# Branch outputs copied by two engines, the spatial-gating product kept in PSUM, and row sums moved: five edits around waits of a six-layer mixer program

## The chip, the cores and the metric

The program runs on one core of a Trainium2 chip, in one launch. Times are device microseconds (us) of that core. The median of three runs of the kernel before is 2889.35 us (2886.4 to 2897.89).

## The reference

Two blocks work on a sequence of 256 tokens with 1024 features. The first block has two layers: an FFN at half weight, a mixer of four branches, an FFN. The second has four layers: a mixer (differential attention, HGRN2, chunked spatial gating, differential attention), a cross attention to a memory of 256 rows, an FFN. All is float32. What matters here:

```python
# first block, mixer: four branches, each with its own projection and gate
merged = (g[:, :, 0] * p_conf + g[:, :, 1] * p_sc
          + g[:, :, 2] * p_swa + g[:, :, 3] * p_fox)
x = x + merged @ w_out[l]

def chunked_sgu(h, w_in, w_out, vnorm_g, w_s, b_s):       # second block, third layer
    u, v = jnp.split(jax.nn.gelu(h @ w_in, approximate=False), 2, axis=-1)
    v = rmsnorm(v, vnorm_g)
    ...
    mixed = jnp.einsum('gts,bnsgc->bntgc', w, v) + b_s.T[None, None, :, :, None]
    return (u * mixed.reshape(B, S, SG_WIDTH)) @ w_out
```

Every `rmsnorm` needs, for each token, the sum of the squares of its 1024 features.

## The kernel before

**Weights.** All weights are cut into 459 units of 1 MB (128 x 2048 float32), in the order of their use. SP loads them into a ring of five slots (line 384) as TensorE frees them. ScalarE rounds each unit to a high part (`wh<-raw`, line 1095) and GpSimd takes the rest as a low part (`wl`, line 399); both work on the unit four ahead of the one that TensorE uses. In ScalarE's code this is `step()`: it stands at the head of what ScalarE does for a unit, so all else that ScalarE does for that unit stands behind the rounding of the unit four later, and that one waits for its load. A product is three matmuls (lines 450 to 452: low x high, high x low, high x high), so activations too are kept as a high and a low part (`ah`/`al`, `mh`/`ml`, `soh`/`sol` and so on): ScalarE writes the high part, VectorE the low part, in pieces, and TensorE starts on the first piece. A unit is 48 matmuls.

**PSUM.** There are four banks `G` of 512 columns for units, and two tiles `S` of 1024 columns, used in turn. `s_bank` makes TensorE wait until the last user of a tile has said that it is done, by the semaphore named there.

**Engines.** Each engine has its own program, written out by hand in the order of its work; semaphores join them. Nothing is scheduled.

**Row sums.** At the head of a stage ScalarE squares the input (line 1153), VectorE adds the squares (line 1782), and TensorE sums them over partitions with a matrix of ones (`row_sums`, lines 533 and 536). ScalarE's square root (line 1168) and VectorE's reciprocal and Newton step (lines 1790 to 1797) give the factor; each unit's result is multiplied by it when it is copied out (line 1832 and others). TensorE does not wait for the factor: units run on unscaled input. Most stages put the row sums behind two units; the differential attention (`diff`) puts them behind one, then a unit of keys, then a unit of values, then the first scores (line 823), which need queries and keys copied out.

**The mixer of four branches (`mix1`, twice).** `branch_part(k)` runs over 20 units: for each branch two gate units, one output unit ("out", k = 2, 7, 12, 17), two gate units. Between the parts stand the four groups of the two attentions (`attention`, `BETWEEN`): scores into an `S` tile, softmax on VectorE and ScalarE, transposes (line 663), copies of the transposed probabilities by VectorE (`pt`, line 2000), the product with the values (line 674). An out unit fills both `S` tiles; VectorE copies the four 512-column pieces to `pb` (line 2128), and the next scores (line 780 and following) wait for their tile. A gate's bank is scaled by VectorE, put through a sigmoid by ScalarE (line 1350) and multiplied by its piece of `pb` and summed (`combine`, lines 2147 to 2155). `low_of(shaped, 0)` makes the low part that out unit k = 7 needs; it is called in `between(0)`, behind the softmax and the scaling of gate 5, and the flag behind it (line 2237) frees an `S` tile.

**The spatial gating (`sgu`).** Two groups of matmuls (line 1006) fill the two `S` tiles. For each, VectorE multiplies by a gain into `stm` in SBUF (line 2687), adds the bias there (line 2690) and multiplies by `su` into `full` (line 2692). Then ScalarE makes the four high pieces (`cut(soh)`, line 1190), VectorE the four low ones (line 1696), and TensorE starts the output units.

**Memory sums.** In one FFN of the first block, eight matmuls (line 524) sum the squares of the memory behind unit 13.

## Time and profile before

| | |
|---|---|
| median of three runs | 2889.35 us |
| profiled execution, its own time | 2891.89 us |
| its span, first to last instruction | 2890.1 us |
| TensorE matmul busy | 2822.5 us (98%), 24180 instructions |
| ScalarE / VectorE / GpSimd busy | 1325.5 / 1072.8 / 2109.6 us |
| mean granted TensorE clock | 0.984 |
| HBM read | 490.05 MB, 171 GB/s over the span |
| chain that ended last: TensorE's share | 87% |

TensorE does nearly all of the span. The granted clock is the share of TensorE's full clock (2.4 GHz) that it had; its two levels are 1.0 and 0.5 (1.2 GHz), so a mean between them says for how much of a stretch the lower one held. A unit's time is read from the distance of the copies that follow each unit.

### The profile page before, as it was taken

To read this page: it belongs to the slowest core of one execution; us is meant where nothing else is said; L and a number is where in the kernel's file an instruction comes from. 1 tells how busy PE (TensorE), PEld (TensorE's weight loads), DVE (VectorE), ACT (ScalarE), POOL (GpSimd) and SP (SyncE) were. 2 spreads that over 40 slices of the span, in tenths; PEclk is the share of its full clock that TensorE was granted. 3 is DMA by queue.
4 is the path that set the end of the run, shared out by engine and by line. 5 is a ranking of instruction groups with operands and counts; after the bars stand their busy time and mean duration, and the time that the engine had idled before them with its cause. 6 is when DMAs were issued, how large, how long until landed. Compare 5 with 4: busy or idle time off the path is not lost.

```text
span 2890.1 us, 55885 instructions
## 1 busy us (share of the span) xinstructions
PE 2822.5 (98%) x24180; PEld 2772.7 (96%) x24180; DVE 1072.8 (37%) x1883; ACT 1325.5 (46%) x1476; POOL 2109.6 (73%) x462
## 2 busy tenths in 40 slices
PE   8999999999999999999999999999999999999998
PEld 8999889999998899999999998999999999999998
DVE  4327543313165443335343145333124331353331
ACT  5344534344345454345443475443354443454442
POOL 6787557878876568866778883659886588767785
PEclk9999999999999899999999999999999999999999
DMA  8964335555554255544445552445554455544453
GB/s 231 215 206 154 130 132 185 195 190 190 192 181 160 103 191 189 185 169 148 170 165 199 191 175 74 161 150 199 192 203 148 146 192 199 179 146 161 175 191 116
DMA packets 74197, 496.88 MB, mean 172 GB/s; under 512 B 8399, under 2 KB 13135, under 8 KB 14968
## 3 DMA queue, kind: packets, MB, share of 16 engines
q1 hardware_dynamic: 68344, 485.88, 47.0%
q10 hardware_dynamic: 5632, 7.62, 2.4%
q8 instruction: 191, 3.13, 0.4%
q14 instruction: 30, 0.25, 0.0%
HBM read 490.05 MB, written 3.41 MB: 171 GB/s over the span
## 4 chain that ended last, share of the span: by engine, by line
PE 87%; issue 3%; POOL 3%; DVE 3%; DMA 2%; ACT 2%; SPq 0%; POOLq 0%; DVEq 0%
PE G L450 21%; PE G L451 21%; PE G L452 21%; PE S L450 5%; PE S L451 5%; PE S L452 5%; POOL wl L399 3%; DMA raw<-w_units 2%; PE G L674 1%; PE S L1024 1%; ACT wh L1095 1%; PE S L823 0%; PE G L846 0%; PE S L786 0%; PE S L533 0%
## 5 line engine op out<-in xcount | busy, mean ns | idle before, releaser
L399 POOL TENSOR_TENSOR wl<-raw,wh 128x2048 fp32r<-128x2048 f32 x458 | 2109.4, 4618 | 751.2 <-ACT wh L1095 729.3
L1095 ACT ACTIVATE wh<-raw 128x2048 fp32r<-128x2048 f32 x456 | 873.9, 1918 | 1050.5 <-DMA raw<-w_units 1050.3
L450 PE MATMUL G<-ah,wl 128*128 128x256 f32 x4304 | 1210.4, 281 | 12.9 <-DVE wl L1742 8.9
L451 PE MATMUL G<-al,wh 128*128 128x256 f32 x4304 | 1201.8, 279 | 0.0
L452 PE MATMUL G<-ah,wh 128*128 128x256 f32 x4304 | 1201.0, 279 | 0.0
L450 PEld LDWEIGHTS G<-ah,wl 128*128 128x128 f32 x4304 | 820.3, 191 | 21.3 <-issue 15.6
L451 PEld LDWEIGHTS G<-al,wh 128*128 128x128 f32 x4304 | 818.5, 190 | 0.6
L452 PEld LDWEIGHTS G<-ah,wh 128*128 128x128 f32 x4304 | 818.0, 190 | 0.0
L450 PE MATMUL S<-gh,wl 128*128 128x256 f32 x1408 | 390.0, 277 | 2.2 <-POOL wl L399 2.2
L452 PE MATMUL S<-gh,wh 128*128 128x256 f32 x1408 | 389.9, 277 | 0.0
L451 PE MATMUL S<-gl,wh 128*128 128x256 f32 x1408 | 389.9, 277 | 0.0
L450 PEld LDWEIGHTS S<-gh,wl 128*128 128x128 f32 x1408 | 265.1, 188 | 2.6 <-issue 2.6
L452 PEld LDWEIGHTS S<-gh,wh 128*128 128x128 f32 x1408 | 264.5, 188 | 0.0
L451 PEld LDWEIGHTS S<-gl,wh 128*128 128x128 f32 x1408 | 264.4, 188 | 0.0
L1895 DVE TENSOR_TENSOR G<-G,root 128x512 f32<-128x512 f32 x88 | 61.5, 698 | 355.0 <-PE G L452 355.0
L1933 DVE SCALAR_TENSOR_TENSOR S<-S,x 128x512 f32<-128x512 f32 x28 | 19.6, 700 | 357.6 <-PE S L452 356.3
L1893 DVE TENSOR_TENSOR G<-G,root 128x512 f32<-128x512 f32 x88 | 61.4, 698 | 181.5 <-PE G L452 181.2
L450 PE MATMUL G<-mh,wl 128*128 128x256 f32 x384 | 108.8, 283 | 3.7 <-DVE ml L2094 3.1
L450 PE MATMUL G<-wh,al 128*128 128x256 f32 x384 | 107.1, 279 | 0.7 <-DVE ll L2536 0.7
L451 PE MATMUL G<-ml,wh 128*128 128x256 f32 x384 | 107.5, 280 | 0.0
L452 PE MATMUL G<-mh,wh 128*128 128x256 f32 x384 | 107.5, 280 | 0.0
L452 PE MATMUL G<-wh,ah 128*128 128x256 f32 x384 | 106.7, 278 | 0.0
(369 smaller groups left out, 3790.3 us busy)
## 6 DMA issues: line engine op xcount, KB each, us to landing
raw<-w_units SPq DMA_DIRECT2D x459, 1024.0 KB, 4.8
bias<-tables ACTq DMA_DIRECT2D x24, 128.0 KB, 3.1
tables<-trow ACTq DMA_DIRECT2D x12, 192.0 KB, 9.1
con<-consts SPq DMA_DIRECT2D x1, 1056.0 KB, 16.4
x<-x_in SPq DMA_DIRECT2D x4, 256.0 KB, 5.6
raw<-w_units SPq DMA_DIRECT2D x4, 256.0 KB, 6.5
memx<-mem_in ACTq DMA_DIRECT2D x1, 1024.0 KB, 7.7
out<-full SPq DMA_DIRECT2D x4, 256.0 KB, 2.5
```

What stands on the lines that cost most here:

```text
L399: pool.tensor_tensor(wl[:, j * UW:(j + 1) * UW], raw[:, j * UW:(j + 1) * UW], wh[:, j * UW:(j + 1) * UW].bitcast(F32), ALU.subtract)\
L450: pe.matmul(out, sl, vh, start=start and k == 0, stop=False, **kw)
L451: pe.matmul(out, sh, vl, start=False, stop=False, **kw)
L452: ins = pe.matmul(out, sh, vh, start=False, stop=stop and k == len(parts) - 1, **kw)
L674: ins = pe.matmul(out, v_of(kc), pt[:, kc * 512 + n * P:kc * 512 + (n + 1) * P], start=kc == 0, stop=kc == nk // P - 1)
L1024: ins = pe.matmul(out[:, h * T:(h + 1) * T], qf[:, f * T + g * P:f * T + (g + 1) * P], kc[:, f * T:(f + 1) * T], start=dc == 0, stop=dc == 1)
L1095: act.activation(wh[:, j * UW:(j + 1) * UW], raw[:, j * UW:(j + 1) * UW], ACT.Copy)\
L1893: dve.tensor_tensor(pairs(gate), pairs(gate), along, ALU.mult).then_inc(scaled, 1)
L1895: dve.tensor_tensor(pairs(value), pairs(value), along, ALU.mult).then_inc(up_scaled, 1)
L1933: dve.scalar_tensor_tensor(xs if last else held[k], held[k], factor, xs, ALU.mult, ALU.add)\
```

## The change

Five edits, in the code's own order:

1. `norm_sums(memn)` is cut in two: four matmuls between the two halves of unit 13, four behind it.
2. The pieces of a branch output are copied by two engines: VectorE the first half of each `S` tile, ScalarE the second (semaphore `half_copied`). The scores' wait for the tile is now for both (`also`), and `combine` for an odd piece waits for ScalarE's copy.
3. In `diff`, the row sums stand behind two units.
4. In `mix1`, `low_of(shaped, 0)` and its flag move up behind `peak(0)`, ahead of `finish(0)`; in the last group the transposed probabilities are copied ahead of the `combine` of gate 14.
5. In `sgu`, the product stays in the `S` tiles through its three steps; ScalarE makes the high part in two pieces, one for each tile, and VectorE the low part in one piece for the first tile and four for the second.

```diff
             def s_bank(by, signals=1):
+                if sbank[0] - len(S) in also:
+                    pe.wait_ge(*also[sbank[0] - len(S)])
                 return bank(S, sbank, sfree, by, signals)
...
-                    outs = [s_bank(copied, 2), s_bank(copied, 2)]
+                    outs = [s_bank(copied), s_bank(copied)]
+                    for n in (2, 1):
+                        also[sbank[0] - n] = (half_copied, c.next(half_copied))
...
                     else:
-                        ins = features(G[(g0 + j) % 4], (n0 + j) % RING, ah, al,
-                                       halfway=(lambda: part(0)) if u == 1 else None)
+                        halfway = (lambda: part(0)) if u == 1 else None
+                        if memory and u == 13:
+                            sums = norm_sums_apart(memn)
+                            halfway = lambda: sums(0, KD // 2)
+                        ins = features(G[(g0 + j) % 4], (n0 + j) % RING, ah, al, halfway=halfway)
                     ins.then_inc(unit_done, 1)
                     if u == 1:
                         part(1)
+                    if memory and u == 13:
+                        sums(KD // 2, KD)
...
-                projection(1, copied, ah, al, acts_ready)
+                projection(2, copied, ah, al, acts_ready)
                 row_sums()
-                projection(1, copied, ah, al)
                 projection(1, copied, ah, al, kind="tokens")
...
                 def branch_part(k):
                     step()
                     if PARTS[k % 5] == "out":
-                        sbank[0] += 2
+                        if k > 5:
+                            act.wait_ge(gate_used, 12 * l + 4 * (k // 5))
+                        act.wait_ge(unit_done, unit[0])
+                        for q in (1, 3):
+                            act.activation(pb[:, q * 512:(q + 1) * 512], s_next()[:, 512:1024], ACT.Copy)\
+                                .then_inc(half_copied, c.one(half_copied))
                         return
...
-                sbank[0] += 2
                 step(2)
                 inputs_read[0] = unit[0]
-                cut(soh)
+                for n in range(2):
+                    tile = s_next()[:, :].rearrange("p (g t) -> p g t", t=P)
+                    act.wait_ge(full_ready, c.next(full_ready))
+                    act.activation(chunks(soh)[:, :, n * P:(n + 1) * P], tile, ACT.Copy)\
+                        .then_inc(acts_high, c.one(acts_high))
...
-                        for q in range(4):
-                            bank = s_next() if q % 2 == 0 else bank
-                            dve.tensor_copy(pb[:, q * 512:(q + 1) * 512],
-                                            bank[:, (q % 2) * 512:(q % 2 + 1) * 512])\
+                        for q in (0, 2):
+                            dve.tensor_copy(pb[:, q * 512:(q + 1) * 512], s_next()[:, 0:512])\
                                 .then_inc(copied, c.one(copied))
...
-                    if u > 1:
+                    if u > 1 and not merged_later:
                         combine(b, u)
...
                     dve.wait_ge(act_out, c.next(act_out))
+                    if u % 2:
+                        dve.wait_ge(half_copied, 8 * l + 2 * BRANCHES.index(b) + u // 2 + 1)
...
                     for k in range(*BETWEEN[g]):
-                        if k == 6:
-                            low_of(shaped, 0)
-                            dve.wait_ge(acts_ready, c.sofar(acts_ready))
-                            dve.memset(flag, 0.0).then_inc(mean_used, c.one(mean_used))
...
-                        branch_part(k)
+                        branch_part(k, k == BETWEEN[3][1] - 1)
...
                 peak(0)
+                low_of(shaped, 0)
+                dve.wait_ge(acts_ready, c.sofar(acts_ready))
+                dve.memset(flag, 0.0).then_inc(mean_used, c.one(mean_used))
                 for g in range(4):
                     finish(g)
                     between(g)
                     turned_copies(pt1, g % 2 + 1, 4)
+                    if g == 3:
+                        combine(BRANCHES[2], 3)
                     merge(g, 0)
...
                 for n in range(2):
                     dve.wait_ge(pe_to_vec, c.next(pe_to_vec))
-                    t = stm[:, n * D:(n + 1) * D]
+                    t = s_next()[:, :]
                     t3 = t.rearrange("p (g t) -> p g t", t=P)
-                    dve.tensor_tensor(t3, s_next()[:, :].rearrange("p (g t) -> p g t", t=P),
-                                           bc(pcol("vnorm", 0, 8), P), ALU.mult).then_inc(copied, c.one(copied))
-                    dve.wait_ge(copied, c.sofar(copied))
+                    tiles.append(t3)
+                    dve.tensor_tensor(t3, t3, bc(pcol("vnorm", 0, 8), P), ALU.mult).then_inc(vec_step, c.one(vec_step))
+                    dve.wait_ge(vec_step, c.sofar(vec_step))
                     dve.tensor_tensor(t, t, sbs[:, :], ALU.add).then_inc(vec_step, c.one(vec_step))
                     dve.wait_ge(vec_step, c.sofar(vec_step))
-                    dve.tensor_tensor(f3[:, :, n * P:(n + 1) * P], t3, u3[:, :, n * P:(n + 1) * P],
-                                           ALU.mult).then_inc(vec_step, c.one(vec_step))
+                    dve.tensor_tensor(t3, t3, u3[:, :, n * P:(n + 1) * P], ALU.mult)\
+                        .then_inc(full_ready, c.one(full_ready))
...
-                lows(full, soh, sol)
+                dve.wait_ge(acts_high, c.next(acts_high))
+                dve.tensor_tensor(low3[:, :, 0:P], tiles[0], high3[:, :, 0:P].bitcast(F32), ALU.subtract)\
+                    .then_inc(copied, c.one(copied))
+                dve.wait_ge(copied, c.sofar(copied))
+                dve.wait_ge(acts_high, c.next(acts_high))
+                for k in range(KD // 2):
+                    g = slice(2 * k, 2 * k + 2)
+                    dve.tensor_tensor(low3[:, g, P:T], tiles[1][:, g, :], high3[:, g, P:T].bitcast(F32), ALU.subtract)\
+                        .then_inc(acts_ready, c.one(acts_ready))
```

The order of instructions at three places (line numbers of the changed kernel are some 4 to 30 higher for the same code). First TensorE at the head of the first `diff` stage, where `S<-full,ones` and `S<-ones,full` are the row sums, `G<-ah` the units of queries and keys, and `G<-wh` the unit of values. Before:

```order
L452 MATMUL G<-ah,wh 128x256
L533 MATMUL S<-full,ones 128x256 x2
L536 MATMUL S<-ones,full 128x1 x4
L450 MATMUL G<-ah,wl 128x256
L451 MATMUL G<-al,wh 128x256
```

With the change:

```order
L456 MATMUL G<-ah,wh 128x256
L546 MATMUL S<-full,ones 128x256 x2
L549 MATMUL S<-ones,full 128x1 x4
L454 MATMUL G<-wh,al 128x256
L455 MATMUL G<-wl,ah 128x256
```

The row sums stood ahead of the unit of keys and now stand ahead of the unit of values. Second, ScalarE in `mix1` around out unit k = 7; `G<-G` are sigmoids, `S,small<-S,small` the exponentials of the next softmax. Before:

```order
L1350 ACTIVATE G<-G 128x512
L1095 ACTIVATE wh<-raw 128x2048
L1290 ACT_TABLE_LOAD
L1290 ACTIVATE S,small<-S,small 128x256 x4
```

With the change:

```order
L1373 ACTIVATE G<-G 128x512
L1113 ACTIVATE wh<-raw 128x2048
L1368 ACTIVATE pb<-S 128x512 x2
L1308 ACT_TABLE_LOAD
L1308 ACTIVATE S,small<-S,small 128x256 x4
```

ScalarE's two copies stand behind the rounding of the weight unit four ahead and ahead of the table load. Third, VectorE in the last group of `mix1` (gates 13 and 14). Before:

```order
L2136 TENSOR_TENSOR G<-G,root 128x512
L2149 TENSOR_TENSOR G<-G,pb 128x512
L2152 TENSOR_TENSOR merged<-merged,G 128x512
L2000 COPY pt_72<-G 128x512 x2
L2260 COPY full<-G 128x2x128
```

With the change:

```order
L2160 TENSOR_TENSOR G<-G,root 128x512
L2026 COPY pt_72<-G 128x512 x2
L2175 TENSOR_TENSOR G<-G,pb 128x512
L2178 TENSOR_TENSOR merged<-merged,G 128x512
L2287 COPY full<-G 128x2x128
```

The copies of the transposed probabilities stood behind the two steps of the merge and now stand ahead of them.

## Rows read from the trace of the kernel before

**Rows 1.** The waits of TensorE (who waited <- for whom: us, times, longest).

```profile
PE G L674 <- DVE pt L2000: 9.2, 4, 3.9
...
PE S L450 <- DVE small L2237: 3.7, 2, 2.0
```

**Rows 2.** Stretches of 20 us: busy time of PE, PEld, DVE, ACT, POOL, granted clock.

```profile
320.00:340.00 20.00, 17.92 (x146) 16.84 (x146) 12.53 (x20) 10.30 (x16) 15.62 (x4) 0.91 0.30 111
...
1000.00:1020.00 20.00, 16.11 (x131) 15.54 (x130) 5.25 (x9) 5.46 (x6) 9.11 (x2) 0.91 0.31 111
...
2180.00:2200.00 20.00, 14.95 (x104) 14.98 (x105) 7.76 (x7) 5.45 (x10) 7.23 (x2) 0.74 0.28 104
```

**Rows 3.** Timeline of PE, first `diff` stage: start, duration, [idle before <- releaser].

```profile
1256.43 2.04 PE L533 MATMUL S<-full,ones 128*128 128x256 f32 x4 [3.28 <-DVE full L1782]
1258.26 1.71 PE L536 MATMUL S<-ones,full 128*128 128x1 f32 x8
...
1273.74 1.03 PE L823 MATMUL S<-kf,qf 64*128 64x128 f32 x10
```

**Rows 4.** The same stage: timeline of ACT, then of DVE.

```profile
1260.01 0.48 ACT L1168 ACTIVATE root<-S,small 128x258 f32<-128x258 f32 x1 [1.64 <-PE S L536]
...
1264.12 0.69 DVE L1832 TENSOR_TENSOR qf<-G,root 128x512 f32<-128x512 f32 x1
1268.41 0.69 DVE L1832 TENSOR_TENSOR kf<-G,root 128x512 f32<-128x512 f32 x1 [3.60 <-PE G L452]
```

**Rows 5.** Timeline of PE and ACT, second `diff` stage.

```profile
2483.62 1.23 PE L533 MATMUL S<-full,ones 128*128 128x256 f32 x4 [3.46 <-DVE full L1782]
...
2488.26 0.48 ACT L1168 ACTIVATE root<-S,small 128x258 f32<-128x258 f32 x1 [2.69 <-issue]
...
2499.97 0.72 PE L823 MATMUL S<-kf,qf 64*128 64x128 f32 x8
```

**Rows 6.** Groups of DVE instructions, shapes apart: xcount | busy us, mean ns | idle before.

```profile
L2128 DVE COPY pb<-S 128x512 f32<-128x512 f32 x32 | 19.9, 684 | 39.3 <-PE S L452 39.3
L2690 DVE TENSOR_TENSOR stm<-stm,sbs 128x1024 f32<-128x1024 f32 x2 | 8.1, 4070 | 0.1
L2687 DVE TENSOR_TENSOR stm<-S,par 128x1024 f32<-128x1024 f32 x2 | 2.4, 1224 | 5.8 <-PE S L1006 5.8
```

**Rows 7.** Timeline of ACT, then PE, spatial gating.

```profile
2177.85 1.91 ACT L1095 ACTIVATE wh<-raw 128x2048 fp32r<-128x2048 f32 x1 [7.20 <-DMA raw<-w_units]
2179.67 2.17 ACT L1190 ACTIVATE soh<-full 128x512 fp32r<-128x512 f32 x4
...
2185.05 0.55 PE L450 MATMUL G<-soh,wl 128*128 128x256 f32 x1 [6.51 <-DVE sol L1696]
```

**Rows 8.** Timeline of DVE, then ACT, first `mix1`, around out unit 7.

```profile
315.93 0.69 DVE L1979 TENSOR_TENSOR prob<-S,small 128x512 f32<-128x512 f32 x1
...
317.88 0.06 DVE L2237 MEMSET small<- 128x1 f32 x1
...
321.42 1.90 ACT L1095 ACTIVATE wh<-raw 128x2048 fp32r<-128x2048 f32 x1
```

**Rows 9.** Timeline of PE behind out unit 7.

```profile
325.11 1.14 PE L780 MATMUL S<-z 64*128 64x256 f32 x8 [0.94 <-DVE pb L2128]
...
328.36 0.58 PE L450 MATMUL G<-ah,wl 128*128 128x256 f32 x1 [0.36 <-DVE merged L2152]
```

**Rows 10.** Timelines of ACT, then PE, behind out unit 12 of the first `mix1`.

```profile
365.85 1.91 ACT L1095 ACTIVATE wh<-raw 128x2048 fp32r<-128x2048 f32 x1 [2.99 <-DMA raw<-w_units]
...
367.77 0.70 PE L780 MATMUL S<-z 64*128 64x256 f32 x2 [0.95 <-DVE pb L2128]
```

**Rows 11.** Timeline of DVE, last group of the first `mix1`.

```profile
391.43 0.70 DVE L2136 TENSOR_TENSOR G<-G,root 128x512 f32<-128x512 f32 x1 [2.96 <-PE G L452]
...
394.57 1.29 DVE L2000 COPY pt<-G 128x512 f32<-128x512 f32 x2
```

**Rows 12.** Groups of PE instructions: xcount | busy us, mean ns | idle before.

```profile
L674 PE MATMUL G<-pt,z 128*64 128x128 f32 x96 | 13.4, 410 | 9.2 <-DVE pt L2000 9.2
```

More of the change, by code:

```diff
@@ L274, in build @@
     x_kept = semaphore("x_kept")
+    half_copied = semaphore("half_copied")
     copied = semaphore("copied")
@@ L417, in _ @@
             gfree, sfree = {}, {}
+            also = {}
             def bank(ring, nxt, free, by, signals=1):
@@ L518, in norm_sums, with norm_sums_apart, part @@
             def norm_sums(src=full):
+                part = norm_sums_apart(src)
+                part(0, KD)
+            def norm_sums_apart(src):
                 out = s_bank(mean_used)
-                for k in range(KD):
-                    if k % 2 == 0:
-                        pe.wait_ge(squares_ready, c.next(squares_ready))
-                    ins = pe.matmul(out[:, 0:T], ones[:, 0:P], src[:, k * T:(k + 1) * T],
-                                    start=k == 0, stop=k == KD - 1)
-                ins.then_inc(sums_ready, 1)
+                def part(first, last):
+                    for k in range(first, last):
+                        if k % 2 == 0:
+                            pe.wait_ge(squares_ready, c.next(squares_ready))
+                        ins = pe.matmul(out[:, 0:T], ones[:, 0:P], src[:, k * T:(k + 1) * T],
+                                        start=k == 0, stop=k == KD - 1, skip_group_check=True)
+                    if last == KD:
+                        ins.then_inc(sums_ready, 1)
+                return part
             def row_sums(tokens=True):
@@ L592, in ffn @@
                     if memory and u == 13:
-                        norm_sums(memn)
                         c.next(acts_ready, KD // 2)
@@ L2118, in mix1, with branch_part @@
                 gates = []
-                def branch_part(k):
+                def branch_part(k, merged_later=False):
                     b, u = BRANCHES[k // 5], (0, 1, None, 2, 3)[k % 5]
@@ L2681, in sgu @@
                     dve.tensor_scalar(v, v, small[:, 22 + n:23 + n], None, ALU.mult).then_inc(s, c.one(s))
-                f3, u3 = chunks(full), chunks(su)
+                u3, high3, low3 = chunks(su), chunks(soh), chunks(sol)
+                tiles = []
                 for n in range(2):
                     dve.wait_ge(pe_to_vec, c.next(pe_to_vec))
-                    t = stm[:, n * D:(n + 1) * D]
+                    t = s_next()[:, :]
                     t3 = t.rearrange("p (g t) -> p g t", t=P)
-                    dve.tensor_tensor(t3, s_next()[:, :].rearrange("p (g t) -> p g t", t=P),
-                                           bc(pcol("vnorm", 0, 8), P), ALU.mult).then_inc(copied, c.one(copied))
-                    dve.wait_ge(copied, c.sofar(copied))
+                    tiles.append(t3)
+                    dve.tensor_tensor(t3, t3, bc(pcol("vnorm", 0, 8), P), ALU.mult).then_inc(vec_step, c.one(vec_step))
+                    dve.wait_ge(vec_step, c.sofar(vec_step))
@@ L2690, in sgu @@
                     dve.tensor_tensor(t, t, sbs[:, :], ALU.add).then_inc(vec_step, c.one(vec_step))
                     dve.wait_ge(vec_step, c.sofar(vec_step))
-                    dve.tensor_tensor(f3[:, :, n * P:(n + 1) * P], t3, u3[:, :, n * P:(n + 1) * P],
-                                           ALU.mult).then_inc(vec_step, c.one(vec_step))
-                    dve.wait_ge(vec_step, c.sofar(vec_step))
-                for k in range(4):
-                    dve.wait_ge(*c.latest())
-                    dve.memset(flag, 0.0).then_inc(full_ready, c.one(full_ready))
-                    dve.wait_ge(*c.latest())
@@ L2699, in sgu @@
-                lows(full, soh, sol)
+                    dve.tensor_tensor(t3, t3, u3[:, :, n * P:(n + 1) * P], ALU.mult)\
+                        .then_inc(full_ready, c.one(full_ready))
+                    dve.wait_ge(full_ready, c.sofar(full_ready))
+                dve.wait_ge(acts_high, c.next(acts_high))
+                dve.tensor_tensor(low3[:, :, 0:P], tiles[0], high3[:, :, 0:P].bitcast(F32), ALU.subtract)\
+                    .then_inc(copied, c.one(copied))
+                dve.wait_ge(copied, c.sofar(copied))
@@ L2700, in sgu @@
+                dve.wait_ge(acts_high, c.next(acts_high))
[3 more added lines that the diff above has]
+                        .then_inc(acts_ready, c.one(acts_ready))
+                dve.wait_ge(acts_ready, c.sofar(acts_ready))
+                dve.memset(flag, 0.0).then_inc(copied, c.one(copied))
                 residual_units()
```

## The prediction

> **What bounds the kernel now.** I read the page first, then TensorE's waits, the granted clock by stretches of 20 us, and the timelines around each wait. TensorE is busy nearly all the time, so only what leaves it idle, or leaves it at the lower of its two clock levels, can be won. The list of its waits is short, and the change aims at the lines in it: 9.2 us for the transposed probabilities, 3.7 us for the flag of line 2237 [rows 1], 3.28 and 3.46 us for the squares of the two `diff` stages [rows 3, 5] and 6.51 us for `sol` [rows 7]. Weights are absent from this list at these places, so their supply has room. To each wait belongs a second price: behind it the clock is at its lower level (1.2 GHz) for a while. The stretch 2180 to 2200 had 0.74 on average, so 0.26 x 20 = 5.2 us of clock were lost in it; 320 to 340 and 1000 to 1020 had 0.91, or 1.8 us each [rows 2].
>
> **The change part by part.** About 0.5% (14 us) is what a measurement of this kernel can tell from no change. The sum is made against the profiled execution (2891.89 us), which stands 2.5 us above the median of the runs shown.
>
> *Row sums of `diff`.* In the first stage TensorE goes idle at 1256.43 - 3.28 = 1253.15 and starts the scores at 1273.74 [rows 3]: 20.6 us for two units and the sums. What would this be without the wait? Queries and keys run first; a unit is 5.5 us (from the copy of the keys at 1268.41, which follows its unit by 0.2, to the scores at 1273.74 [rows 3, 4]). The sums took 1256.43 to 1259.97, 3.5 us [rows 3], at the lower clock; half of it, 1.8, is my estimate at the full one. Then the unit of values, 5.5. Together 12.8. The squares have then been summed long before (the wait was only 3.28 behind one unit, and a unit is 5.5). What is late next is the scores: the factor and the copies of queries and keys now have one unit of cover where they had two. From the root's start at 1260.01 to the end of the first copy at 1264.81 are 4.8 us [rows 4]; with a second copy of 0.7 and the flag it is 5.6, so the scores wait some 0.2 us. New time 13.0, gain 7.6. In the second stage 2480.16 to 2499.97 are 19.8 us [rows 5]. There ScalarE began the root only at 2488.26, held by its own issuing [rows 5]; I leave that time as it is, add 5.6, and get 13.7; gain 6.1. Together 13.7. Each queue's own load keeps its place: ScalarE's bias loads are issued ahead of the root in both kernels.
>
> *Spatial gating.* VectorE's add with both inputs in SBUF took 4.07 us where the product of the same size with one input in PSUM took 1.22 [rows 6]. With all three steps of that second kind VectorE has both tiles done about 5 us sooner. That is not what TensorE gets: ScalarE's queue holds a rounding that waits for its load and ends at 2177.85 + 1.91 = 2179.76 [rows 7], and the two pieces of `soh` stand behind it. At 2.17 us for the whole [rows 7] they end at 2180.85 and 2181.95; VectorE's first low piece (1.22) lies beside the second, then a quarter piece of some 0.4: TensorE starts at 2182.6, not 2185.05 [rows 7]. Gain 2.45. Of the 5.2 us of clock [rows 2] I take back 2, between 0 (a wait of 4.1 remains, and waits of 3.3 and 3.5 had a slow stretch behind them [rows 3, 5]) and 5.2. Together 4.4.
>
> *Low part ahead, copies by two engines, out unit 7.* The flag came at 317.88 [rows 8]; it now comes while VectorE waits for the exponentials. Next late is the other `S` tile, which the probabilities free at 316.62 [rows 8]: the unit starts 1.3 us earlier, not 2.0, and ends near 322.3. VectorE's first copy (0.62, from 19.9 us for 32 [rows 6]) ends near 323.1. ScalarE's stands behind its rounding, which ends at 323.32 [rows 8]; with some 0.55 for a copy (a quarter of 2.17 [rows 7]) the tile is free at 323.9. So ScalarE decides, and the scores start at 324.0, not 325.11 [rows 9]. VectorE has two copies less ahead of the transposed probabilities and of the merge, and both end under the scores and the values: the next unit starts near 326.1, not 328.36 [rows 9]. Gain 2.3 in each of the two mixers. In the first, the slow clock of 320 to 340 [rows 2] followed waits that fall from over 3 us [rows 1, 9] to under 2; I take 1.6.
>
> *Out unit 12.* ScalarE's rounding ends at 367.76 [rows 10], later than the unit, and its copy at 368.4; the scores started at 367.77 [rows 10]. Loss 0.6 in each mixer. The copies for units 2 and 17 have a unit or more of cover; if this were gone, 1.2 us of ScalarE each would show.
>
> By the Trainium skill's "ScalarE: Activation LUTs", in its rules for kernel authors, plain element-wise work belongs on VectorE, up to about three times as fast in bf16. The rows do not bear it out for float32 (0.62 against some 0.55); at three times VectorE's time each tile behind units 7 and 12 would be free 1.3 us later, and the sum 5 us smaller, an estimate from that page.
>
> *Last group.* VectorE scaled gate 14 until 392.13, then waited for a sigmoid and merged, and copied the probabilities from 394.57 on in 1.29 us [rows 11]. The copies now start at 392.13 and TensorE goes on at 393.4, not 395.9. Gain 2.4 in each mixer. The merge comes behind, two steps of 0.7, under 16 matmuls with the values, 2.2 us (13.4 for 96 [rows 12]); the gate unit that needs its bank has some 0.6 us to spare. The stretch 1000 to 1020 is this place in the second mixer; of its 1.8 us of clock [rows 2] I take 1.4, and as much in the first.
>
> *Memory sums.* The same eight matmuls, no wait of TensorE there: nothing.
>
> Sum: 13.7 + 4.4 + first mixer (2.3 + 1.6 - 0.6 + 2.4 + 1.4 = 7.1) + second mixer (2.3 - 0.6 + 2.4 + 1.4 = 5.5) = 30.7 us. Against the profiled execution 2861.2, against the median 2858.7; I forecast 2859 us.
>
> **The rivals.**
>
> *The wait moves to the scores of `diff`.* Cover and chain are 5.5 and 5.6 us, so any delay of ScalarE shows. In the second stage its root started at 2488.26, though the sums began at 2483.62 and, at the 3.5 us of the first, were done by 2487.1 [rows 3, 5]: 1.1 us late at least. If both stages lose 2 us so, and 1.7 of clock behind it, 7 us go: 2866. For it: no slack. Against: VectorE and ScalarE have nothing else to do there.
>
> *ScalarE's copies set the pace.* At four places (units 7 and 12, two mixers) the scores wait for a copy behind a rounding that waits for a load. At 2 us later than counted: 8 us go, 2867.
>
> *The clock gives more back.* If shorter waits keep the full clock also behind the long scores of the mixers and in the gating: some 11 us more, 2848. For it: 0.74 in the gating alone is 5.2. Against: those scores are thin matmuls, and the change leaves them.
>
> *It does not do what it says.* If the weights, not these waits, set TensorE's pace, each wait comes back behind the next unit: 2889. Against: no wait for weights in rows 1.
>
> *Slower.* The same four places, with loads late: TensorE, until now four units ahead of a late load, waits for it at once. Rounding ended some 1 us behind the unit [rows 8, 10]. From 30.7/4 = 7.7 us later at each of the four the gain is gone; at 12 us later the time is 2859 + 48 = 2907. The loads of rows 7 and 10 arrive within a unit, so it is unlikely.
>
> **How the numbers follow.** Forecast 0.56, scores of `diff` 0.12, ScalarE's copies 0.10, more clock 0.14, no effect 0.06, slower 0.02. The range 2846 to 2873 takes in the first four with their unknowns (the clock at 0 or in full: 6.4 less or 8 more; both middle rivals together: 15 less). Faster by over 0.5% is below 2875: the first four with a small tail off, 0.90; within 0.5%: 0.08; slower: 0.02.
>
> **What would show it.** TensorE's waits after: line 533's form (now 546) and the flag gone; a wait for `sol` near 4 us; the wait for transposed probabilities near 1.3 twice; the wait for `S` tiles now released by ScalarE's copy, near 1 us behind unit 7 and 1.5 behind unit 12; scores of `diff` 13 to 14 us behind the first unit. The clock of 1240 to 1280 us at 1.0. I am wrong if the waits shrink and the span does not, or if the scores of `diff` wait over 2 us.

## The result, and the profile after

The changed kernel takes 2875.9 us (median of 9 runs, 2860.85 to 2891.19); the kernel before, run beside it, 2896.26 us (9 runs, 2886.4 to 2906.44). The ratio is 0.993, 95% interval 0.9911 to 0.9949: some 20 us faster, where 30 were forecast; 2875.9 lies above the range. The profiled execution took 2880.76 us (span 2878.8), with a mean granted clock of 0.989.

TensorE's waits of the changed kernel (who waited <- for whom: us, times, longest):

```profile
PE S L799 <- ACT pb L1368: 4.4, 4, 1.5
PE S L842 <- DVE small L2331: 4.4, 6, 2.2
...
PE G L454 <- ACT kc L1238: 4.2, 1, 4.2
...
PE G L454 <- DVE merged L2178: 3.2, 4, 1.2
...
PE G L691 <- DVE pt L2026: 2.3, 2, 1.2
```

The waits that were aimed at are gone or smaller: the flag is absent, the transposed probabilities cost 2.3 us instead of 9.2 [rows 1], the gating 4.2 instead of 6.51 [rows 7], and `S` tiles are now released by ScalarE's copy. Two lines are not where they were forecast: the scores of `diff` (L842) wait up to 2.2 us, and the merge (L2178) costs 3.2.

The same stretches as [rows 2] in the changed kernel (us, busy time and count of PE, PEld, DVE, ACT, POOL, granted clock, DMA share, GB/s), with one from the second FFN:

```profile
320.00:340.00 20.00, 16.71 (x142) 15.51 (x141) 12.88 (x20) 14.21 (x28) 13.72 (x3) 1.00 0.40 132
500.00:520.00 20.00, 20.00 (x172) 20.00 (x171) 4.44 (x8) 7.25 (x6) 16.11 (x4) 1.00 0.52 193
1000.00:1020.00 20.00, 18.83 (x169) 18.41 (x168) 7.66 (x12) 6.64 (x7) 13.19 (x3) 1.00 0.40 145
2180.00:2200.00 20.00, 20.00 (x148) 20.00 (x149) 3.66 (x10) 5.29 (x6) 8.57 (x3) 0.85 0.31 107
```

And 500 to 520 in the kernel before:

```profile
500.00:520.00 20.00, 20.00 (x179) 20.00 (x178) 5.44 (x8) 7.14 (x6) 17.32 (x4) 1.00 0.56 189
```

The last line is a surprise. Both executions have TensorE busy without a gap and the full clock, in code that the change leaves alone, yet one runs 179 matmuls in 20 us and the other 172. In the trace the matmuls of a unit start 113 ns apart in the one and 118 ns in the other, and the whole second FFN takes 180.5 us before and 187.3 after. A stage is counted here from its first unit's matmul to that of the next stage. So the two profiled executions are compared stage by stage, with the repeats of the experiments below:

| stage (us) | before, two profiles | changed, three profiles | forecast gain | gain of the means |
|---|---|---|---|---|
| both mixers | 495.3, 491.2 | 482.6, 485.7, 485.2 | 12.6 | 8.7 |
| first `diff` | 139.0, 137.2 | 134.8, 131.7, 132.5 | 7.6 | 5.1 |
| second `diff` | 137.2, 136.7 | 131.2, 130.8, 134.0 | 6.1 | 4.9 |
| spatial gating | 104.3, 103.7 | 102.2, 101.5, 100.8 | 4.4 | 2.5 |
| FFN with the memory sums | 188.0, 188.0 | 188.1, 188.1, 188.1 | 0 | -0.1 |

The stages that the change touches gain 21.2 us together, which is what the runs show. The forecast's shortfall is thus in its terms, and the next views show where.

**The gating.** Granted clock of the kernel before, behind its wait, then of the changed kernel:

```profile
2180.70:2185.00 4.30, 0.00 (x0) 0.00 (x0) 4.30 (x2) 2.11 (x5) 3.65 (x1) 0.50 0.53 223
2185.10:2190.90 5.80, 5.80 (x27) 5.80 (x28) 1.61 (x3) 0.00 (x0) 0.00 (x0) 0.50 0.01 3
```

```profile
2179.20:2179.80 0.60, 0.00 (x0) 0.00 (x1) 0.56 (x3) 0.59 (x2) 0.60 (x1) 0.50 1.03 437
2179.90:2185.90 6.00, 6.00 (x28) 6.00 (x29) 0.83 (x4) 0.00 (x0) 1.70 (x1) 0.50 0.02 4
```

Before, the lower level began at 2180.7, while TensorE was idle: 4.3 us of it cost nothing, 5.8 were worked at half speed. After, 6.0 were. In this profile the shorter wait gave no clock back, though the mean of the stretch rose from 0.74 to 0.85. Over the seven profiles here of kernels with this wait (4.0 to 4.2 us), 3.4 to 6 us were worked at half speed, against 5.8 and 5.3 in the two profiles of the kernel before. What is left of the wait is ScalarE's (timeline of ACT, DVE, then PE, changed kernel):

```profile
2175.07 1.91 ACT L1113 ACTIVATE wh<-raw 128x2048 fp32r<-128x2048 f32 x1 [7.60 <-DMA raw<-w_units]
2176.89 1.92 ACT L1670 ACTIVATE soh<-S 128x1024 fp32r<-128x1024 f32 x2
...
2168.88 1.23 DVE L2720 TENSOR_TENSOR S<-S,su 128x1024 f32<-128x1024 f32 x1
...
2179.83 0.55 PE L454 MATMUL G<-soh,wl 128*128 128x256 f32 x1 [4.23 <-ACT kc L1238]
```

VectorE is done at 2170.1; ScalarE stands idle for 7.60 us before a rounding whose load is not there, with the high part of the finished product queued behind it. The profile names a copy of a memory unit (`kc`) as what ended the wait: it stands in the same queue right behind the high part, and ends at 2179.78.

**The first `diff` stage** (timeline of DVE, then PE, changed kernel, and the last line of the view of `bias`):

```profile
1265.73 0.43 DVE L1823 SCALAR_TENSOR_TENSOR root<-S,root 128x258 f32<-128x258 f32 x1
1268.56 0.69 DVE L1858 TENSOR_TENSOR qf<-G,root 128x512 f32<-128x512 f32 x1 [2.40 <-DMA bias<-tables]
...
1270.50 4.41 DVE L2338 TENSOR_TENSOR small<-par 64x1 f32<-64x1 f32 x1
...
1270.03 2.03 PE L842 MATMUL S<-kf,qf 64*128 64x128 f32 x16 [2.23 <-DVE small L2331]
...
DMA to landing us min/median/max: 2.9/3.2/7.9
```

The factor is ready at 1266.16, but VectorE copies queries and keys only at 1268.56: ahead of the copies its program waits for the bias loads (`bias_in`), of which one took 7.9 us. The first softmax alone reads the bias.

**The mixers** (timeline of PE, then DVE, then POOL, changed kernel, first mixer):

```profile
329.64 1.14 PE L799 MATMUL S<-z 64*128 64x256 f32 x8 [0.80 <-ACT pb L1368]
...
338.81 0.39 PE L454 MATMUL G<-ah,wl 128*128 128x256 f32 x1 [1.25 <-DVE merged L2178]
...
370.76 0.70 PE L799 MATMUL S<-z 64*128 64x256 f32 x2 [1.52 <-ACT pb L1368]
...
334.44 2.46 DVE L1985 SCALAR_TENSOR_TENSOR small<-par,small 128x4 f32<-128x4 f32 x1
336.93 0.16 DVE L1988 TENSOR_TENSOR small<-par,small 128x4 f32<-128x4 f32 x1
...
332.24 4.64 POOL L400 TENSOR_TENSOR wl<-raw,wh 128x2048 fp32r<-128x2048 f32 x1
```

A step on 128 x 4 numbers took 2.46 us, and its neighbour of the same size 0.16. It ends at 336.90, GpSimd's subtraction at 336.88. The merge stands behind it, and TensorE waits 1.25 us for the merge where it had not waited before. The product of L2338 above (64 x 1, 4.41 us, to 1274.91) ends with a subtraction too.

### The profile page after: what moved, and what is told of

Read it like the earlier page. It is cut to its first block, busy times and chain, and to the rows that moved or that the text cites. A ratio compares the mean times of both kernels' runs of the same rounds, so it can differ in the third digit from the quotient of the medians.

```text
span 2878.8 us, 55910 instructions
## 1 busy us (share of the span) xinstructions
PE 2822.3 (98%) x24180; PEld 2771.7 (96%) x24180; DVE 1066.5 (37%) x1865; ACT 1333.4 (46%) x1490; POOL 2108.9 (73%) x462
## 4 chain that ended last, share of the span: by engine, by line
PE 86%; POOL 4%; DMA 3%; issue 3%; DVE 2%; ACT 2%; ACTq 0%; SPq 0%; POOLq 0%; DVEq 0%
PE G L454 21%; PE G L456 21%; PE G L455 21%; PE S L454 5%; PE S L456 5%; PE S L455 5%; POOL wl L400 4%; DMA raw<-w_units 2%; PE G L691 1%; PE S L1042 1%; ACT wh L1113 1%; DMA bias<-tables 0%; PE S L842 0%; PE S L799 0%; PE S L805 0%
## 5 line engine op out<-in xcount | busy, mean ns | idle before, releaser
L455 PE MATMUL G<-wl,ah 128*128 128x256 f32 x384 | 107.2, 279 | 0.0
```

What stands on the lines that cost most here:

```text
L455: pe.matmul(out, sh, vl, start=False, stop=False, **kw)
```

## The experiments

**Both kernels again.** No edit. The kernel before:

> The kernel before once more, for the pace of its matmuls. At the full granted clock the matmuls of the units follow each other at 113 ns in some stretches and at 118 ns in others (4% of a stage of 181 us is 7 us); the two profiled executions differ in this in code that the change does not touch. Theory 'drawn anew': here some FFN of the first block (first, second or third) has another pace than in the first profile of this kernel (202.0, 180.5, 181.5 us), by 6 to 8 us. Rival 'the order of the program sets it': the same three times as in the first profile, within 1 us.

The changed kernel:

> The changed kernel once more. Theory 'drawn anew': the first FFN (209.4 us) or the second one (187.3 us) comes back at 202 or at 180.5, or another of the FFNs goes to 188; the stages that the change touches keep their waits (4.2 us in the spatial gating, 2.2 and 1.2 before the scores of diff, 1.2 at the merge of the mixers) within 0.3 us. Rival 'the change sets the pace': 209 and 187 again and no other FFN slow.

Measured: 2887.18 us and 2872.40 us. Before: first FFN 203.9, second 180.5, third 181.5 us; its first FFN now ran 1380 of its 1581 counted matmuls at 118 ns, where it had been 272 (counted are the distances from one matmul of a unit to the next; 116 to 125 ns count as 118). Changed: first FFN 202.5 (it was 209.4), second 180.5 (187.3), third 188.1 (181.5). Stretches of the second and the third FFN, changed kernel again:

```profile
500.00:520.00 20.00, 20.00 (x179) 20.00 (x178) 6.96 (x10) 8.65 (x6) 16.90 (x5) 1.00 0.49 173
700.00:720.00 20.00, 20.00 (x173) 20.00 (x172) 5.57 (x9) 8.63 (x6) 15.98 (x5) 1.00 0.50 167
```

The pace of 118 ns moved from one FFN to another without an edit: it is drawn anew in each execution, and the change does not set it. Whether the change moves the odds, two profiles of the kernel before cannot show. For that kernel the 6 to 8 us of the expectation did not come (its first FFN moved by 1.9 us). The waits came back, except that the scores of the first `diff` waited 0.62 us instead of 2.23: that wait hangs on when the bias lands.

**Three places.** The left and the new waits, each with one move: in `diff` VectorE's wait for the bias, in the gating ScalarE's order, in the mixers VectorE's order.

```diff
-                dve.wait_ge(bias_in, bias_loads[0] + 16 * 8)
-                bias_loads[0] += 16 * 8
...
                 copy_units(1, qf)
                 copy_units(1, kf)
                 keys_ready()
                 tokens_unit(0)
+                dve.wait_ge(bias_in, bias_loads[0] + 16 * 8)
+                bias_loads[0] += 16 * 8
...
-                step(2)
-                inputs_read[0] = unit[0]
+                step(1)
                 for n in range(2):
                     tile = s_next()[:, :].rearrange("p (g t) -> p g t", t=P)
...
-                copy_memory(unit[0] - 2, 2)
+                copy_memory(unit[0] - 1, 2)
+                step(1)
+                inputs_read[0] = unit[0]
                 copy_memory(unit[0] - 1, 3)
...
                     merge(g, 0)
+                    if g == 0:
+                        merge(g, 1)
                     if g < 3:
                         peak(g + 1)
...
-                    merge(g, 1)
+                    if g > 0:
+                        merge(g, 1)
```

> Three waits that were left or new after the change, each with its theory; the stages are apart, so each is read from its own stage. (1) diff: VectorE waits for the bias loads before it copies queries and keys, though only the softmax reads the bias; here it waits behind the copies. Theory: the waits of 2.23 and 1.17 us before the scores fall under 0.3, and with the first one its stretch of lower clock goes; the stages take 134.8 - 2.2 - 1.7 = 130.9 and 131.2 - 1.2 = 130.0 us. Rival (the factor is late): both waits stay over 1 us. (2) Spatial gating: ScalarE makes the high part ahead of the rounding that waits for its load. Theory: the wait of 4.23 us goes, and the stage takes 98 us, or 94.6 if the 6.8 us at half clock behind it go too. Rival (the low part or a bank is late): a wait of 2 us or more stays. (3) Mixers: the merge of the first attention's second gate stands ahead of the next maximum, whose step with both inputs in SBUF took 2.45 us here and 0.16 before, and ended when GpSimd's subtraction ended. Theory (VectorE is held by GpSimd): the waits of 1.25 and 1.04 us for the merge go, nothing else moves, 1.2 us less in each mixer. Rival (VectorE has too much to do): a wait of 1 us or more comes back in the same group. Together some 11 to 16 us below the changed kernel: ratio to the kernel before 0.988.

Measured: 2861.98 us, ratio 0.9868 (0.9845 to 0.989). First and second `diff` 130.6 and 130.2 us, without a wait over 0.3 before the scores; gating 93.5 us, without a wait; no wait of 1 us for the merge (0.28 us, before the unit ahead of it). ScalarE in the gating (timeline), and two stretches there:

```profile
2156.57 1.92 ACT L1113 ACTIVATE wh<-raw 128x2048 fp32r<-128x2048 f32 x1 [3.38 <-DMA raw<-w_units]
2158.40 1.00 ACT L1669 ACTIVATE soh<-S 128x1024 fp32r<-128x1024 f32 x1
2160.64 1.03 ACT L1669 ACTIVATE soh<-S 128x1024 fp32r<-128x1024 f32 x1 [1.24 <-DVE S L2724]
...
2165.23 1.92 ACT L1113 ACTIVATE wh<-raw 128x2048 fp32r<-128x2048 f32 x1 [3.07 <-DMA raw<-w_units]
```

```profile
2165.00:2175.00 10.00, 10.00 (x91) 10.00 (x90) 0.70 (x1) 5.05 (x5) 4.94 (x2) 1.00 0.52 201
2175.00:2195.00 20.00, 20.00 (x179) 20.00 (x179) 9.78 (x18) 11.93 (x15) 17.63 (x4) 1.00 0.53 171
```

With the wait gone altogether the clock stays at 1.0: 8.7 us less than in the changed kernel's first profile, of which the wait is 4.2, half of the 6.0 us at the lower level 3.0, and the rest a better pace (97 matmuls at 118 ns, not 544). The three later runs with this move had 574 such matmuls there and took 94.9 us each: 7.3 us less, the 4.2 and the 3.0 alone. In this profile all three theories hold for the waits, though that of `diff` not in the later ones, as shown below; the mixers' totals (483.2 us together, against 484.5 on average with the change as it is) move by less than the two waits.

**GpSimd in halves.**

```diff
-                pool.tensor_tensor(wl[:, j * UW:(j + 1) * UW], raw[:, j * UW:(j + 1) * UW],
-                                   wh[:, j * UW:(j + 1) * UW].bitcast(F32), ALU.subtract)\
-                    .then_inc(low_ready, 1)
+                for a in (j * UW, j * UW + UW // 2):
+                    ins = pool.tensor_tensor(wl[:, a:a + UW // 2], raw[:, a:a + UW // 2],
+                                             wh[:, a:a + UW // 2].bitcast(F32), ALU.subtract)
+                ins.then_inc(low_ready, 1)
```

> The changed kernel with GpSimd's subtraction of a unit cut in two halves of 1024 columns (2.3 us each by the 4.6 of the whole), nothing else moved. Theory 'a step of VectorE with both inputs in SBUF is held until GpSimd's running instruction ends': the step of the maximum that took 2.45 us in the first mixer (line 1985, 0.16 where GpSimd was idle) and the products of lambda that took 4.4 us in diff (line 2338, 0.14 in the kernel before) now end when a half ends, so none takes over 2.5 us, and the wait for the merge (1.25 and 1.04 us) shrinks or goes. Rival 'VectorE is late by its own queue': these steps keep 2.45 and 4.4 us within 0.3.

Timeline of DVE, then POOL:

```profile
330.48 0.52 DVE L1986 SCALAR_TENSOR_TENSOR small<-par,small 128x4 f32<-128x4 f32 x1
331.03 2.32 DVE L1989 TENSOR_TENSOR small<-par,small 128x4 f32<-128x4 f32 x1
...
1273.78 2.21 DVE L2339 TENSOR_TENSOR small<-par 64x1 f32<-64x1 f32 x1
...
326.25 7.09 POOL L401 TENSOR_TENSOR wl<-raw,wh 128x1024 fp32r<-128x1024 f32 x3
...
1273.60 2.38 POOL L401 TENSOR_TENSOR wl<-raw,wh 128x1024 fp32r<-128x1024 f32 x1 [0.28 <-ACT wh L1114]
```

Three halves end near 328.6, 331.0 and 333.34; the two steps end at 331.00 and 333.35. The product took 2.21 us instead of 4.41 and ends with its half, at 1275.99 against 1275.98. So these steps wait for GpSimd. The wait for the merge stayed (1.48 and 1.46 us): cut in two, the subtraction holds first the one step and then the next. By the Trainium skill's "SBUF — State Buffer", section "Who interferes with whom", a VectorE instruction with two SBUF inputs contends with a GpSimd instruction that reads SBUF, and the order of issue decides which of them is blocked. The trace agrees, by these end times. They also read the costs of [rows 6] and the wait of [rows 7] anew (kernel before, DVE, then POOL):

```profile
2166.74 3.88 DVE L2690 TENSOR_TENSOR stm<-stm,sbs 128x1024 f32<-128x1024 f32 x1
2170.66 1.23 DVE L2692 TENSOR_TENSOR full<-stm,su 128x1024 f32<-128x1024 f32 x1
...
2180.39 4.52 DVE L1696 TENSOR_TENSOR sol<-full,soh 128x512 fp32r<-128x512 f32 x1 [0.56 <-ACT soh L1190]
...
2164.97 4.56 POOL L399 TENSOR_TENSOR wl<-raw,wh 128x2048 fp32r<-128x2048 f32 x1 [0.47 <-ACT wh L1095]
2170.73 5.63 POOL L399 TENSOR_TENSOR wl<-raw,wh 128x2048 fp32r<-128x2048 f32 x1 [1.19 <-ACT wh L1095]
2179.84 4.51 POOL L399 TENSOR_TENSOR wl<-raw,wh 128x2048 fp32r<-128x2048 f32 x1 [3.49 <-ACT wh L1095]
```

The add of 4.07 us on average was no slow form: it ends at 2170.62, 1.1 us behind GpSimd's end at 2169.53. The product of the same kind, which began 0.07 us ahead of a subtraction, took 1.23, and that subtraction took 5.63 instead of 4.56. The wait of 6.51 us for `sol` was mostly such a hold too: the first low piece took 4.52 us and ended at 2184.91, 0.56 behind GpSimd's end at 2184.35. In the changed kernel the low pieces read the product from PSUM, and the first takes 1.23. (The 2893.38 us of this run hold four FFNs at 118 ns, of 187.3 to 188.1 us, and are no price of the halves.)

**VectorE alone copies** (ScalarE's copies and their semaphore taken out, `for q in range(4)` on VectorE as before the change; the moves stay).

> The changed kernel with VectorE copying all four pieces of a branch output again; the other edits stay. Theory 'ScalarE's copies give almost nothing': what they win behind unit 7 (before 0.95 + 0.78 + 0.36 = 2.1 us of waits, after 0.80 + 0.46 = 1.3) they lose behind unit 12 (0.95 against 1.52): each mixer takes as long as with them, within 1 us, apart from the pace of the matmuls. Rival, from the prediction: ScalarE's copies carry 1.0 of the 2.3 us at unit 7 and the mixers are 1.5 us longer or more each without them.

Measured: 2860.00 us; mixers 238.5 and 238.9. TensorE's waits behind units 7 and 12 of the first mixer:

```profile
322.12 1.14 PE L797 MATMUL S<-z 64*128 64x256 f32 x8 [0.94 <-DVE pb L2147]
324.05 0.66 PE L691 MATMUL G<-pt,z 128*64 128x128 f32 x8 [0.78 <-DVE pt L2019]
325.38 0.38 PE L454 MATMUL G<-ah,wl 128*128 128x256 f32 x1 [0.67 <-DVE merged L2171]
...
362.67 0.70 PE L797 MATMUL S<-z 64*128 64x256 f32 x2 [0.94 <-DVE pb L2147]
```

Behind unit 7 ScalarE's copies save 1.1 us (2.4 us of waits here, 0.80 + 0.46 with them), behind unit 12 they cost 0.6 (0.94 here, 1.52 with them). Yet the mixers are shorter without ScalarE's copies, not longer, even by more than the 1 us allowed, and the rival falls. That led to the next two.

**The three places with VectorE's copies, and with ScalarE's at unit 7 alone.**

> The three places of the run before, and VectorE copies all four pieces of a branch output. Theory 'ScalarE's copies cost the mixers time' (with VectorE alone they took 238.5 and 238.9 us, with both engines 241.8 to 243.4 and 240.8 to 242.3): the mixers take 238 to 240 us each again, diff, gating as in the run with three places (130.6, 93.5, 130.2), and the whole is 2 to 6 us below 2862, ratio to the kernel before 0.985. Rival 'it was the pace of the matmuls, which is drawn anew': the mixers take 241 to 243 us, and the ratio stays at 0.987.

> The three places, and ScalarE copies its two pieces behind out unit 7 alone; behind the other three VectorE copies all four. Theory 'each engine where it is free': the waits behind unit 7 are as with two engines (1.0 + 0.28 us against 0.94 + 0.78 + 0.67 with VectorE alone), the wait behind unit 12 as with VectorE alone (0.94 against 1.3 to 1.6): 1.1 us less per mixer than with VectorE alone, 2 us in all. Rival 'what ScalarE's copies cost is at unit 7 too' (the exponentials and the next rounding stand behind them): the mixers are no shorter, or longer by 1 us or more, than with VectorE alone.

Measured: 2856.46 us, ratio 0.9873 (0.9844 to 0.9902), mixers 242.9 and 239.4; and 2863.22 us, ratio 0.9887 (0.9854 to 0.992), mixers 239.6 and 240.9. The first theory falls: with VectorE alone the mixers took 482.4 us together, with both engines 483.2, so most of the 477.4 of the run before was a draw (of its 7.1 us below the changed kernel's 484.5, some 2 are the waits of 1.25 and 1.04 for the merge, which did not come in that run). The waits of the second are as expected (0.80 + 0.47 us behind unit 7, 0.94 behind unit 12), 1.1 us less per mixer than with VectorE alone; the totals cannot show it, but TensorE's idle time in the two mixers together does (11.1 us against 14.0).

In `diff` these two runs show a limit of the move of the bias wait. The scores waited 0 and 0.98 us with VectorE's copies and 0.53 and 1.35 with ScalarE's at unit 7 (first and second stage). Timeline of ACT, then PE, second `diff` stage of the latter:

```profile
2462.20 1.98 ACTq L1327 DMA_DIRECT2D bias<-tables  x3
2464.23 0.48 ACT L1188 ACTIVATE root<-S,small 128x258 f32<-128x258 f32 x1 [2.22 <-issue]
...
2469.82 1.47 PE L844 MATMUL S<-kf,qf 64*128 64x128 f32 x14 [1.35 <-DVE small L2339]
```

The sums were done at 2462.91, but ScalarE issued bias loads until 2464.18 and began the root only then, 1.3 us late; the scores wait for it. So with the bias wait out of the way the next late step is ScalarE's own issuing.

**The copies without the moves** (`low_of(shaped, 0)` and its flag back in `between(0)`, gate 14's merge back ahead of the copies of `pt`).

> The changed kernel with the two moves on VectorE in the mixers undone (the low part of unit 7 and its flag again behind gate 5, the merge of gate 14 again ahead of the copies of the transposed probabilities); the copies by two engines stay. Theory 'the moves carry the mixers' gain, the copies nothing': the flag's 2.0 us and the 3.7 to 3.9 us for the transposed probabilities are back, and the two mixers take together 489 to 496 us, as in the kernel before (491.2 and 495.3) against 482.6 to 485.7 with the whole change. Rival 'the copies carry 2 us of each mixer, as forecast at unit 7': 488 us or less.

Measured: 2883.78 us; mixers 246.9 + 244.0 = 490.8 us, as in the kernel before. TensorE's waits in the first mixer:

```profile
316.86 0.38 PE L454 MATMUL S<-mh,wl 128*128 128x256 f32 x1 [2.04 <-DVE small L2263]
323.45 1.14 PE L799 MATMUL S<-z 64*128 64x256 f32 x8 [0.44 <-DVE pb L2153]
...
364.13 0.70 PE L799 MATMUL S<-z 64*128 64x256 f32 x2 [1.66 <-ACT pb L1368]
392.21 2.88 PE L691 MATMUL G<-pt,z 128*64 128x128 f32 x16 [3.98 <-DVE pt L2026]
```

The two moves on VectorE carry most of the mixers' gain. The copies by two engines win 1.0 us behind unit 7 (0.44 + 0.67 against 0.95 + 0.78 + 0.36 [rows 9]) and lose 0.7 behind unit 12 (1.66 against 0.95 [rows 10]).

**Memory sums in four pairs**, within and behind units 13 and 14.

```diff
+                memory_sums = []
...
-                            halfway = lambda: sums(0, KD // 2)
+                            halfway = lambda: sums(0, 2)
+                            memory_sums.append(sums)
+                        if memory and u == 14:
+                            halfway = lambda: memory_sums[0](4, 6)
...
-                        sums(KD // 2, KD)
+                        sums(2, 4)
+                    if memory and u == 14:
+                        memory_sums[0](6, KD)
```

> The changed kernel with the memory sums in four pairs of matmuls (within and behind units 13 and 14) instead of two groups of four. Up to now the matmuls run at 113 ns ahead of these sums and at 118 ns behind them, to the end of that FFN, in all six profiles (188.0 to 188.1 us against 180.5 of the same stage at 113); behind the row sums, which are pairs, 113 ns came back in most stages. Theory 'what stands between the units sets the pace behind it': with pairs the pace is 113 ns again behind unit 14 and the stage takes 181 to 182.5 us. Rival 'the place sets it, or chance': 188 us.

Measured: 2871.98 us; this FFN 184.2 us. It is 113 ns behind unit 14 as the theory has it (178 matmuls from 1160 to 1180, 172 in the changed kernel), but 184.2, not 181 to 182.5. Between the pairs the pace went 113, 118, 113, 118, 113: each pair turned it round. (In the trace each of these float32 matmuls shows as two, so a pair here is four there; each of the two row sums of an FFN is one matmul of the program and two in the trace.) The run below tells whether that is a rule.

**All of it, and the changed kernel beside it.** The three places, ScalarE's copies at unit 7 alone, the sums in pairs:

> The three places, ScalarE's copies behind out unit 7 alone, and the memory sums in four pairs. Theory 'the parts add': diff 131, gating 94 to 95, mixers 237 to 240 us each, and the FFN with the memory sums 184 instead of 188 us; with the usual draws of pace in the other FFNs that is about 4 us below the runs with three places (2862, 2856 and 2863 us): 2852 to 2860, ratio to the kernel before 0.985. Rival 'the pairs only drew well once': the FFN with the sums takes 188 us again and the ratio is 0.987 or more.

> The changed kernel beside it on the same chip, once more, for its ratio to the kernel before and one more profile. Theory 'the stages that the change touches gain some 25 us, and the pace that each execution draws in the FFNs moves the total by up to 7 us per FFN': ratio between 0.990 and 0.994 (18 to 29 us), single times spread over 20 us or more, and the profile's sum of the touched stages 20 to 28 us below that of the kernel before. Rival 'the gain is 30 us as forecast and the first comparison was unlucky': ratio 0.9895 or below.

Measured: 2856.20 us, ratio 0.9865 (0.9826 to 0.9904), and 2872.93 us, ratio 0.9919 (0.9892 to 0.9946; 10 runs, 2861.51 to 2884.24). In the first, the FFN with the sums took 190.6 us: it entered them at 118 ns (172 matmuls from 1100 to 1120) and left them at 118. Four pairs leave the pace as they found it; they do not cure it, and the rival stands. The rest adds as forecast (`diff` 131.4 and 130.4, with waits of 0.34 and 0.36 us before the scores, gating 94.9, mixers 478.6 together). The second confirms the first comparison; its touched stages took 852.6 us, 23.2 and 16.1 below the two profiles of the kernel before.

The four kernels with the three places lie at 2856 to 2863 us, 10 to 20 us below the changed kernel and some 35 below the one before; their intervals overlap, so none of them is the best.

## Why the prediction was wrong in size

Of the 9.5 us between the 30.7 of the sum and the 21.2 that the stages gained, 3.7 are missing in `diff`, 1.9 in the gating and 3.9 in the mixers.

*Row sums of `diff`: the mechanism right, what comes late next wrong.* 13.7 us were forecast, 10.0 came. The step that failed is "Each queue's own load keeps its place: ScalarE's bias loads are issued ahead of the root in both kernels." The issue keeps its place, but VectorE waits for the landing ahead of the copies, and the copies now have one unit of cover. In the kernel before the bias had landed when the factor was ready, so the trace shows no wait there; the diff does not touch the line, and the program had to be read for it. With the wait moved the two stages gain 7.0 and 6.2 us (means of the four kernels with the three places), 13.2 in all: the term was right otherwise, the 5.6 us of the factor's chain too. It is the rival "the wait moves to the scores of `diff`", and its sign, a wait of over 2 us, came (2.23), but mostly by another late step than the one named there. The step named there, ScalarE's late root, is real as well: with the bias wait moved it left 0.3 to 1.4 us before the scores in five of the eight stages of those four kernels.

*Spatial gating.* The wait was sized well: 2.45 us forecast, 2.3 in the profile, 4.23 left where 4.1 was expected, behind the rounding as said. Why the wait had been 6.51 was not seen: the sum goes by the pieces' own durations, and GpSimd's hold on the first low piece does not stand in it. What failed is "Of the 5.2 us of clock [rows 2] I take back 2". The mean clock of 2180 to 2200 counts time in which TensorE was idle; only 5.8 us were worked at half speed, 2.9 us lost, and a wait of 4.0 to 4.2 keeps most of that (3.4 to 6 us at half speed). With no wait it came back.

*Mixers.* 12.6 us were forecast, 8.7 came. Unit 7 (its four waits together 4.1 us before, 2.0 after; 2.3 forecast), unit 12 (0.4 to 0.6 lost in the two mixers, 0.6 forecast) and the last group (2.5 and 2.7 us, 2.4 forecast) are right. Missed is the new wait for the merge, 1.25 and 1.04 us: no term stands for it, as the 128 x 4 step was taken at its old 0.16 us, while with all earlier steps sooner it falls into GpSimd's subtraction. The rest is clock and pace. TensorE's idle time in the two mixers fell from 20.8 and 21.2 us to 14.3 to 14.5, by 6.6 of the 8.2 forecast for the waits; its busy time fell by 2.1, where 4.4 were forecast as clock. The time at the lower level fell from 54.6 and 44.4 us to 37.6 to 41.0, worth some 4.8 by an estimate at half speed, and the pace lost some 1.5 (1033 and 1087 matmuls at 118 ns before, 1250 to 1525 after); about 1 us stays open.

*Copies by two engines.* The waits are as written: of the 2.1 us won at unit 7, 1.3 are the low part's (its wait fell from 2.04 to 0.77), and the copies alone win 1.0 there and lose 0.6 to 0.7 behind unit 12. Of this edit alone some 0.3 to 0.5 us per mixer is left.

*Memory sums.* Nothing, as forecast.

*The rest of the miss* is no term. The first changed profile also drew 13 us more of the pace of 118 ns than that of before (8460 of 22045 counted matmuls at 118 ns against 5598 of 22046, 4.5 ns each), and the kernel before came out at 2896 us beside it where the forecast started from 2889. The range allowed for neither: it was built from terms alone, while two single times of one kernel differ by up to 30 us.

## What to carry to other kernels

When a chain loses cover, list every semaphore that its engine waits for ahead of it, also those that show no wait today; and count what the lower clock costs only where TensorE works. A duration far above that of its neighbour of the same shape may be a wait in disguise: compare its end with those of GpSimd before calling it a rate. Where stages of untouched code move by 7 us from one execution to the next, read gains stage by stage.

## What was not expected of the hardware

At a granted clock of 1.00 the 256-column matmuls ran at one of two paces, 113 or 118 ns from start to start, for whole stages. By the Trainium skill's "TensorE: Matmul & The Clock Gate" ("Wait — 56ns, not 53.3ns?") back-to-back matmuls at the full clock start their columns over 2.4 GHz and some 2.5 ns apart, an estimate of 109 ns for 256 columns; neither pace here is that, in a stream where each matmul has a weight load of its own. A pace mostly holds until other matmuls come between the units, but not always: in the first FFN of eight of the thirteen profiles here (the one of before, the one of after and those of eleven runs) it changed from one unit to the next with nothing between. At the second of an FFN's two row sums it turned round: in 103 of the 104 FFN executions the matmuls behind it ran at the other pace than those between the two sums, in 86 of them at 113 ns. Behind memory sums in groups of four or eight it was always 118. What sets it ahead of these is open, and so an FFN of the same code takes 180.5 or 187.3 us.
